# Attention products with 64 columns of weights instead of 128, in a decoder block on eight cores

**Trace summary.** How to read it: one execution, slowest core, us unless ns; L and a number is a source line. 1 busy time by engine, 2 the same in 40 slices (tenths; PEclk the granted TensorE clock), 3 DMA queues, 4 the chain that set the end, 5 groups by cost and what they waited for, 6 DMA issues and landing times.

```text
span 1055.4 us, 16792 instructions; the slowest of 8 cores (1052.7 to 1055.4 us)
## 1 busy us (share of the span) xinstructions
PE 973.6 (92%) x5626; PEld 519.9 (49%) x5626; DVE 596.6 (57%) x837; ACT 370.4 (35%) x631; POOL 50.4 (5%) x62
## 2 busy tenths in 40 slices
PE   1566699999999699999999999999999999999997
PEld 1333477857587354444445444444444444444443
DVE  4444523568867654344456634847575656666477
ACT  4354414774566642222225533020212111121343
POOL 4000011000000010000000100000000000000000
PEclk9887899999999999999999999999999999999999
DMA  9934132142041398110244090050505040410033
GB/s 241 235 102 141 41 55 47 22 77 26 1 73 16 42 190 157 14 20 1 41 78 143 2 153 7 1 80 2 80 1 79 2 69 12 50 31 1 1 160 160
DMA packets 47121, 69.95 MB, mean 66 GB/s; under 512 B 3008, under 2 KB 31808, under 8 KB 47040
## 3 DMA queue, kind: packets, MB, share of 16 engines
q0 software_dynamic: 36704, 32.18, 22.5%
q1 hardware_dynamic: 10336, 36.71, 10.7%
HBM read 92.67 MB, written 8.39 MB: 96 GB/s over the span
## 4 chain that ended last, share of the span: by engine, by line
PE 86%; issue 4%; DMA 3%; DVE 3%; ACT 3%; DVEq 0%; POOL 0%; ACTq 0%; POOLq 0%
PE psf L397 63%; PE psf L441 9%; PE psf L445 6%; DMA arena<-w_in 3%; PE psf L452 3%; PE psf L475 1%; ACT arena L719 1%; PE psf L523 1%; PE psf L517 1%; PE psf L555 1%; ACT arena L710 1%; DVE arena L944 1%; PE psf L537 1%; PE psf L587 1%; DVE arena L924 1%
## 5 line engine op out<-in xcount | busy, mean ns | idle before, releaser
L397 PE MATMUL psf<-arena 128*128 128x512 bf16 x3072 | 665.5, 379 | 0.1
L397 PEld LDWEIGHTS psf<-arena 128*128 128x128 bf16 x3072 | 299.9, 98 | 359.2 <-issue 0.3
L825 ACT ACTIVATE arena<-psf 128x512 f32<-128x512 f32 x128 | 76.4, 597 | 309.7 <-PE psf L397 309.7
L1003 DVE SCALAR_TENSOR_TENSOR arena<-psf,arena 128x512 f32<-128x512 f32 x224 | 166.8, 750 | 30.6 <-PE psf L397 11.8
L441 PE MATMUL psf<-arena 128*128 128x512 bf16 (+1 forms) x480 | 126.1, 407 | 44.8 <-DVE arena L891 41.8
L991 DVE SCALAR_TENSOR_TENSOR arena<-psf,arena 128x512 bf16<-128x512 f32 x128 | 88.5, 691 | 138.0 <-ACT arena L825 138.0
L961 DVE TENSOR_TENSOR arena<-psf,arena 128x512 f32<-128x512 f32 x64 | 44.2, 691 | 96.9 <-PE psf L397 96.9
L441 PEld LDWEIGHTS psf<-arena 128*128 128x128 bf16 x480 | 47.4, 104 | 95.7 <-issue 60.4
L799 ACT ACTIVATE arena<-psf 128x512 f32<-128x512 f32 x64 | 38.1, 597 | 123.5 <-PE psf L397 123.5
L776 ACT ACTIVATE arena<-arena 128x512 bf16<-128x512 f32 (+1 forms) x98 | 60.2, 620 | 60.3 <-DVE arena L924 33.0
L712 ACT ACTIVATE arena<-psf 128x512 bf16<-128x512 f32 (+1 forms) x65 | 37.5, 579 | 89.8 <-PE psf L441 68.0
(11 more groups left out here) (70 smaller groups left out, 525.0 us busy)
## 6 DMA issues: line engine op xcount, KB each, us to landing
arena<-xh SPq DMA_DIRECT2D x48, 512.0 KB, 8.6
arena<-w_m POOLq DMA_DIRECT2D x16, 1024.0 KB, 16.1
arena<-w_in POOLq DMA_DIRECT2D x20, 512.0 KB, 8.7
y<-arena SPq DMA_DIRECT2D x16, 512.0 KB, 2.6
arena<-w_out POOLq DMA_DIRECT2D x1, 2048.0 KB, 23.9
arena<-btab SPq DMA_DIRECT2D x3, 512.0 KB, 3.6
arena<-w_po POOLq DMA_DIRECT2D x4, 384.0 KB, 7.6
arena<-gmix_b SPq DMA_DIRECT2D x1, 512.0 KB, 8.4
```

The lines of the kernel that those rows point to most:

```text
L397: inst = pe.matmul(o, lhsT=l, rhs=r, start=i == 0, stop=i == len(pairs) - 1)
L825: act.activation(out=rtmp[no % 2], in_=w512(ps), func=AF.Relu).then_inc(relu_done, 1)
L1003: dve.scalar_tensor_tensor(out=hbuf[s][:, hs], in0=w512(full(dve, key)), scalar=r2[:, s:s + 1], in1=hbuf[s][:, hs], op0=ALU.mult, op1=ALU. ...
```

**Old kernel.**

| | before |
|---|---|
| time, median of 3 (lowest to highest) | 1058.84 us (1058.28 to 1059.0) |
| the profiled execution's own time | 1057.46 us |
| its span, slowest of 8 cores (lowest) | 1055.4 us (1052.7) |
| PE busy | 973.6 us (92%) |
| DVE busy | 596.6 us (57%) |
| ACT busy | 370.4 us (35%) |
| PE busy, 290 to 310 / 310 to 330 / 330 to 350 / 350 to 363 / 363 to 380 us | 20.00 / 19.45 / 15.64 / 9.75 / 14.88 us |
| DVE busy, the same stretches | 12.82 / 15.27 / 14.10 / 7.55 / 12.09 us |
| ACT busy, the same stretches | 12.31 / 15.28 / 13.40 / 6.76 / 11.86 us |
| mean of one ACT instruction from float32, 128x512 (L776) / 64x512 (L752) | 629 / 629 ns |
| granted TensorE clock, the same stretches | 1.00 / 1.00 / 1.00 / 0.87 / 1.00 |

**Computes.**

```python
def _dilated_window_attention(q, k, v, dilation, n_steps, slopes):
    ...
    s = jnp.einsum('znqhd,znkhd->znhqk', qb, kb) * (Dh ** -0.5)
    ...
    s = jnp.where(valid[None, :, None], s + bias[None, None], -jnp.inf)
    lse = jax.nn.logsumexp(s, axis=-1)
    p = jnp.exp(s - lse[..., None])
    o = jnp.einsum('znhqk,znkhd->znqhd', p, vb).reshape(Z, Lp, H, Dh)[:, :L]
...
    wts = jax.nn.softmax(jnp.stack(lses, axis=0), axis=0)
    merged = jnp.sum(wts[..., None] * outs, axis=0)
```

**Modification.** The two 64-column halves of each product become two matmuls. The numerators of both heads of a pair go to one bank (first head on partitions 0 to 63, second on 64 to 127), the denominators of both to the other in the same places; in group 2 the four quarters of the one bank are ordered so. A unit of groups 1 and 0 claims both banks at its start, and both are finished by its last block. Logarithm, exponential and quotient then run once over 128 partitions instead of twice over 64. The number of product matmuls goes from 288 to 576, with the same number of moving rows in each.

```diff
+            def product(num, den, block, p, rhs, o, start, stop):
+                last = []
+                for out, ones in ((num, False), (den, True)):
+                    for hh in range(0 if out is None else 2):
+                        col = V_COL[2 * p + hh] + (64 if ones != (hh == 1) else 0)
+                        n = rhs[hh].shape[-1]
+                        inst = pe.matmul(out[64 * hh:64 * hh + 64, o:o + n], lhsT=block[:, col:col + 64], rhs=rhs[hh],
+                                         start=start, stop=stop, skip_group_check=True)
+                    if out is not None:
+                        last.append(inst)
+                return last
...
                         if gi == 2:
                             key = ("pv", 2, u, 0)
                             ps = claim(pe, key)
-                            for h in range(4):
-                                pT = pTl[(t0 + 2 * u + h // 2) % NPT]
-                                for i, j in enumerate((1, 0)):
-                                    inst = pe.matmul(ps[:, h * 128:(h + 1) * 128], lhsT=Vg[:, j * 16 + u, V_COL[h]:V_COL[h] + 128],
-                                                     rhs=pT[:, i * 256 + (h % 2) * 128:i * 256 + (h % 2) * 128 + 128],
-                                                     start=i == 0, stop=i == 1)
-                            inst.then_inc(ps_full[at[key][0]], 1)
-                        elif gi == 1:
+                            for p in range(2):
+                                pT = pTl[(t0 + 2 * u + p) % NPT]
+                                for k in range(2):
+                                    o = p * 256 + k * 128
+                                    for i, j in enumerate((1, 0)):
+                                        inst = product(ps if k == 0 else None, ps if k else None, Vg[:, j * 16 + u, :], p,
+                                                       [pT[:, i * 256 + hh * 128:i * 256 + hh * 128 + 128] for hh in range(2)], o,
+                                                       i == 0, i == 1)
+                            inst[0].then_inc(ps_full[at[key][0]], 1)
+                            continue
+                        num, den = [claim(pe, ("pv", gi, u, k)) for k in range(2)]
+                        if gi == 1:
                             r, p = u // 2, u % 2
-                            for hh in range(2):
-                                h = 2 * p + hh
-                                key = ("pv", 1, u, hh)
-                                ps = claim(pe, key)
-                                for j in (1, 2, 3, 4, 0):
-                                    pT = pTl[(t0 + 4 * u + (j - 1 if 0 < j < 4 else 3)) % NPT]
-                                    if 0 < j < 4:
-                                        o, q, n = (j - 1) * 128, hh * 256, 256
-                                    elif j == 4:
-                                        o, q, n = 384, hh * 128, 128
-                                    else:
-                                        o, q, n = 0, 256 + hh * 128, 128
-                                    inst = pe.matmul(ps[:, o:o + n], lhsT=Vg[:, j * 4 + r, V_COL[h]:V_COL[h] + 128], rhs=pT[:, q:q + n],
-                                                     start=j == 1, stop=j == 0, skip_group_check=True)
-                                inst.then_inc(ps_full[at[key][0]], 1)
+                            for j in (1, 2, 3, 4, 0):
+                                pT = pTl[(t0 + 4 * u + (j - 1 if 0 < j < 4 else 3)) % NPT]
+                                if 0 < j < 4:
+                                    o, q, n = (j - 1) * 128, (0, 256), 256
+                                elif j == 4:
+                                    o, q, n = 384, (0, 128), 128
+                                else:
+                                    o, q, n = 0, (256, 384), 128
+                                inst = product(num, den, Vg[:, j * 4 + r, :], p, [pT[:, a:a + n] for a in q], o, j == 1, j == 0)
...
+                        for k in range(2):
+                            inst[k].then_inc(ps_full[at[("pv", gi, u, k)][0]], 1)
...
                     if j == 0:
-                        pe.wait_ge(at_done, 8 + 2 * (T + 1))
+                        pe.wait_ge(at_done, 5 + T)
                     dense(pe, ("at", j, T), [(wat[:, kc, es_], aT[:, kc, ts]) for kc in range(2)])
...
                 p, q4 = u // 4, u % 4
                 ts = slice(q4 * 512, (q4 + 1) * 512)
                 emptied(act, out_tiles(0, u))
-                for hh, den in enumerate((slice(64, 128), slice(0, 64))):
-                    n = 2 * u + hh
-                    if u:
-                        act.wait_ge(rcp_done, n - 1)
-                    act.activation(out=lnd[den, :], in_=acc[den, 2 * p + hh, ts], func=AF.Ln).then_inc(ln_done, 1)
-                for hh, den in enumerate((slice(64, 128), slice(0, 64))):
-                    n = 2 * u + hh
-                    num = slice(64 * hh, 64 * hh + 64)
-                    act.wait_ge(ln_done, n + 1)
-                    if u:
-                        act.wait_ge(at_done, n - 1)
-                    act.activation(out=rcp[num, :], in_=lnd[den, :], func=AF.Exp, scale=-1.0).then_inc(rcp_done, 1)
+                if u:
+                    act.wait_ge(rcp_done, u)
+                act.activation(out=lnd, in_=acc[:, 2 * p + 1, ts], func=AF.Ln).then_inc(ln_done, 1)
+                act.wait_ge(ln_done, u + 1)
+                if u:
+                    act.wait_ge(at_done, u)
+                act.activation(out=rcp, in_=lnd, func=AF.Exp, scale=-1.0).then_inc(rcp_done, 1)
...
         def quotients(dve, u):
             p, q4 = u // 4, u % 4
             ts = slice(q4 * 512, (q4 + 1) * 512)
-            for hh in range(2):
-                rows = slice(64 * hh, 64 * hh + 64)
-                dve.wait_ge(rcp_done, 2 * u + hh + 1)
-                dve.tensor_tensor(out=aT[rows, p, ts], in0=acc[rows, 2 * p + hh, ts], in1=rcp[rows, :], op=ALU.mult).then_inc(at_done, 1)
+            dve.wait_ge(rcp_done, u + 1)
+            dve.tensor_tensor(out=aT[:, p, ts], in0=acc[:, 2 * p, ts], in1=rcp, op=ALU.mult).then_inc(at_done, 1)
```

More of the change, by code:

```diff
@@ L558, in pe_program @@
                         else:
                             p, q4 = u // 4, u % 4
-                            for hh in range(2):
[L561 to L574, removed]
+                            for i, j in enumerate((4 * q4 + 1, 4 * q4 + 2, 4 * q4 + 3, 4 * q4 + 4, 4 * q4)):
+                                pT = pTl[(t0 + 17 * p + j) % NPT]
+                                if i < 3:
+                                    o, q, n = i * 128, (0, 256), 256
+                                elif i == 3:
+                                    o, q, n = 384, (0, 128 if j == 16 else 256), 128
+                                else:
+                                    o, q, n = 0, (0, 128) if j == 0 else (128, 384), 128
+                                inst = product(num, den, Vg[:, j, :], p, [pT[:, a:a + n] for a in q], o, i == 0, i == 4)
@@ L784, in act_program @@
                             reciprocal_of(u)
-            act.wait_ge(at_done, 16)
+            act.wait_ge(at_done, 8)
             for q0 in range(4):
@@ L1092, in pool_program @@
                 if W_ORDER[i] == "gp0":
-                    pool.wait_ge(at_done, 16)
+                    pool.wait_ge(at_done, 8)
                     pool.dma_start(out=wo, in_=w_out_v).then_inc(wo_in, 16)
```

**Effect.** The edit hardly moved the run time (+0.47%).

The changed kernel takes 1063.68 us (median of 4 runs, 1062.65 to 1064.32) where the kernel before took 1058.56 us beside it: ratio 1.0047, 95% interval 1.003 to 1.0065. It is 5.1 us slower. A second measurement on another occasion gave 1062.3 against 1058.3 us, ratio 1.0041 (1.0026 to 1.0056), so 4.0 us. Some executions run in a slower state, with a lower granted clock on all cores of a die; the times and ratios here are medians of the others.

A forecast was written before the change was run, and what follows sets the result against it. TensorE was taken to bound the affected stretch until about 320 us, then VectorE and ScalarE in the last group and drain. Savings 1.2 + 1.6 less 1 us for pairs gave 1.8 us faster: 1057.0 us, range 1054.5 to 1061.5.

The forecast's parts named there:

- Two 64-column matmuls in different halves overlap: Product matmuls on TensorE: narrow pairs in different column halves run together, as in the pooling, so streamed work does not double.
- the rival put down beside the forecast: Product pairs don't overlap: 21.1 us more TensorE work, less 2.8 us saved, 1077 us; slower by over 0.2% got 0.21.
- At most 1 us in all for pairs that don't hide completely: Product matmuls on TensorE: the cost term for incompletely overlapping pairs, at most 1 us over the whole kernel.
- Logarithm, exponential and quotient over 128 partitions instead of twice over 64 save 2.8 us behind 320 us: ScalarE and VectorE, last group and drain: halved instructions save 1.2 us behind the last unit, 1.6 us in four units.
- The first bank of a unit fills only with the second, up to 0.44 us later, which leaves 0.4 us a unit of the 0.7 us of a quotient: Four units after 320 us: VectorE's chain loses a 0.7 us quotient but waits up to 0.44 us, 0.4 us net each.
- the 1.6 us in the sum: Term for the four units after 320 us: 0.4 us net saved in each, 1.6 us together.

**Why the prediction was wrong.**

The prediction was 1057.0 us (range 1054.5 to 1061.5), 1.8 us faster; the kernel took 1063.7 us and became 5.1 us slower, 4.0 us when it was measured again.

**The main cause: each unit of products (the 8 or 10 products of a few score tiles, which ran in one go with 128 columns of weights) now changes the width of the weights twice, from 128 to 64 columns and back, and pays about 0.23 us for it, however many products it has.** Before, a unit of eight products took 0.45 us up to the next wide matmul, and its first product followed the scores after 0.22 us; now it takes 0.57 us and follows after 0.31 us. The ten-product units grew from 0.88 to 1.00 us, and so by the same amount. With 16 and 8 units in the first two attention groups, in which TensorE is the bound, that is 3.7 and 1.8 us; the groups grew by 3.6 and 1.7 us.

Three experiments show that it is the change of width and nothing else in those units. One pair of 64-column matmuls of 16 rows each, put ahead of every unit of the kernel before, made the first group just as long (57.0 to 60.6 us) as all products in narrow pairs did. Two 128-column matmuls in its place, so as many added instructions, left it at 57.8 us. With the first group's units run by two, so with half of its changes of width, that group of the changed kernel became 2.3 us shorter, where the same regrouping of the kernel before gave 0.4 us.

The Trainium skill, page "TensorEngine Tiling (Array Packing)", section Key Properties, says that a change of tiling mode, and not that of the tile alone, drains TensorE. The traces agree in so far as the first weights of the other width are never loaded under the matmuls ahead of them, and give the price here: 0.09 to 0.10 us at the way in and 0.12 us at the way out (at full clock). Whether TensorE drains or only holds the load back, they don't show.

Point by point:

- *Two 64-column matmuls in different halves overlap.* Right: both start within 0.004 us, a pair every 0.056 us. So the rival put down beside the forecast, pairs that run one after the other and 21.1 us more work on TensorE, did not come.
- *At most 1 us in all for pairs that don't hide completely.* This step failed. The pairs cost nothing and the edges of the units 0.22 to 0.23 us each. In the 28 units up to about 324 us that is 28 x 0.22 = 6.2 us; measured were 3.6 + 1.7 us in the first two groups and 0.8 us up to the 20th of the 34 score tiles of the last (each tile one step of scores), 6.1 us. The cost was looked for inside a stream of like pairs and not where the form changes. The pooling before showed it: a 64-column matmul starts 0.10 us after the 16-row matmul of full width ahead of it, where two of full width in that order are 0.02 us apart. This timeline of the kernel before, in the pooling, has both:

```profile
371.39 0.17 PE L589 MATMUL psf<-arena 128*128 128x16 bf16 x1
371.41 0.22 PE L587 MATMUL psf<-arena 128*128 128x128 bf16 x1
371.47 0.17 PE L589 MATMUL psf<-arena 128*128 128x16 bf16 x1
371.57 0.25 PE L587 MATMUL psf<-arena 128*64 128x128 bf16 x2
```

- *Logarithm, exponential and quotient over 128 partitions instead of twice over 64 save 2.8 us behind 320 us.* Right in kind, and in size when all is counted: from the 20th score tile of the last group on, the changed kernel wins 1.2 us up to the 31st, 0.4 us up to the pooling (cores with 6.8 us at half clock, a granted clock of 0.5, in both) and 1.1 us in the pooling, 2.7 us. That the sizes meet is in part luck, since the 2.7 us are net of the edges of four more units, which the forecast did not count there. The three instructions did halve: each runs once, over 128 partitions, in 0.63, 0.63 and 0.68 us. With these instructions alone put back into halves the kernel took 1069.2 us, 6.5 to 7.6 us more than without, part of it at half clock.
- *The first bank of a unit fills only with the second, up to 0.44 us later, which leaves 0.4 us a unit of the 0.7 us of a quotient.* The wait is there: on core 5 VectorE's sums in the last group waited 0.2 us for products before and 3.2 us now, 0.4 us a unit. But 0.7 less 0.44 is 0.26 us, so four units give 1.0 us and not the 1.6 us in the sum; that would have made the forecast 1.2 us faster. What the wait costs by itself was not isolated.

By the medians of the cores the stages add up to 3.6 + 1.7 - 0.8 - 1.1 + 0.6 (behind the gates; 0.3 when measured again) = 4.0 us, or 3.7 us when measured again. The time is that of the slowest core, and to that scatter adds. The first measurement had 5.1 us. The 1.1 us over the sum are not settled. The input stage, whose code is the same, ended at 175.2 us on the slowest core of the first profile, where the median core was at 171.5 us; on the kernel before it ended between 170 and 173 us, and when the changed kernel was measured again between 169 and 172 us. So a scatter of it on the slowest core is likely.

**What to carry to other kernels.**

Narrow tiles side by side cost nothing in throughput here, but going into them and out of them cost some 0.2 us each time, so they should be gathered: count the changes of form, not the matmuls, and run several units behind one another or leave them in the form of their neighbours. Work saved on engines that wait for TensorE pays only in the stage in which they set the pace, and a cost on TensorE has to be counted in all the other stages too. When an experiment adds instructions, read its stages and not its total alone, and give it a control of equal length. Where a stage is short of work and the clock falls in it, compare only cores with the same time at the lower clock: 0.6 to 1.3 us of one stage went with it here.

**What the runs showed of the hardware that had not been expected.**

- A pair of 128-to-64-to-128 changes costs 0.21 to 0.23 us with one pair between them or with sixteen.
- 64 more matmuls in a program of some 5,600 made the pooling stage 2.9 to 3.2 us longer (median core) and up to 4.8 us on one core. On all cores TensorE stood still behind the same matmul, for up to 4.4 us, until 0.9 to 1.6 us after a transfer of 16 KB on the instruction queue had landed, which fell into a stretch of full DMA engines.
- With the same kernel on the same chip, cores differ in how long the granted clock is 0.5 around TensorE's idle stretches: 3.4, 6.8 or 13.6 us in the kernel before, 6.8 or 17.0 us in the changed one. With the halves back it was 20.5 us on every core, though TensorE's work was the same.
